# Two-layer diffusion backbone: four moves around the ends of a layer and the store of the result

### What does this kernel compute?

```python
def rms_norm(x, g):
    xf = x.astype(F32)
    y = xf * lax.rsqrt(jnp.mean(xf * xf, axis=-1, keepdims=True) + EPS)
    return (y * g.astype(F32)).astype(x.dtype)
...
    h = rms_norm(x, lw['norm1_g']) * (1 + sc1) + sh1      # start of a layer
    (aq, af_f, af_b, ai, ag, bq, bk, bv, cu, dq, dk, dv) = _split(h @ lw['w_in'], IN_SIZES)
...
    x = x + g2 * moe(h2, lw['w_router'], lw['b_router'], lw['w_eg'], lw['w_eu'], lw['w_ed'],
                     lw['w_sg'], lw['w_su'], lw['w_sd'])  # end of a layer
```

### Which lines change?

At the end of a layer VectorE copies the last rows to `Ylast` before it adds `acc_first` to `acc`, and a drain follows the adds. In layer 0 TensorE does the last pair's down products before both modulation blocks, where it did one block first. In layer 1 the shift is told known before the scaling; it was told after it. The result is stored in four parts of two chunks, each told by VectorE after its second chunk, where it was one store told at the end; in layer 1's last residual the announcements after each chunk to ScalarE are left out.

```diff
--- before.py
+++ after.py
@@ -668,9 +668,10 @@
                         sp.wait_ge(h_read, 1).then_inc(h_read, -1)
                     load_down(job_down(x), expert("w_down", slice(r, r + 1)))
             sums_back()
-            sp.wait_ge(y_ready, 1).then_inc(y_ready, -1)
-            sp.dma_start(O["yT"], xT[:, :, :]).then_inc(y_stored, 16)
-            sp.wait_ge(y_stored, 16)
+            for c in range(0, KC, 2):
+                sp.wait_ge(y_ready, 1).then_inc(y_ready, -1)
+                sp.dma_start(O["yT"][:, c:c + 2, :], xT[:, c:c + 2, :]).then_inc(y_stored, 16)
+            sp.wait_ge(y_stored, 16 * KC // 2)
 
 
         @block.gpsimd
@@ -1304,10 +1305,6 @@
                         hidden(u % 2)
                         before = (u, job_down(x)) + ends
                 v.restart(), a.restart()
-                if l == 0:
-                    sl.restart(SLOTS[1])
-                    mod_block()
-
                 def last_pair_down():
 
                     pe.wait_ge(at_ready, 2).then_inc(at_ready, -2)
@@ -1325,6 +1322,8 @@
 
                 last_pair_down()
                 if l == 0:
+                    sl.restart(SLOTS[1])
+                    mod_block()
                     mod_block()
                     mod_turned(mod_pair[0])
                 flush()
@@ -1751,6 +1750,8 @@
                                                             rstd[:, t0:t1], ALU.mult, ALU.mult)
                         last.then_inc(h_scaled, 1)
 
+                if l > 0:
+                    tell(shift_known)
                 inverse_root()
                 if l == 0:
                     modulated(*START_MODS[0])
@@ -1761,7 +1762,7 @@
                 if l == 0:
                     modulated(*START_MODS[2])
                     modulated(*START_MODS[3])
-                tell(shift_known)
+                    tell(shift_known)
                 if l > 0:
                     for m in NORM_MODS:
                         modulated(*m)
@@ -2028,6 +2029,10 @@
                             return vec.scalar_tensor_tensor(xT[:, c, P:T], o[:, P:T], mT[:, l, s, c, 1:2], xT[:, c, P:T],
                                                             ALU.mult, ALU.add)
                         take(add)
+                        if s == 5 and not squared:
+                            if c % 2:
+                                tell(y_ready)
+                            continue
                         tell(x_ready)
                         if squared and c > KC - SUMMED:
                             sum_squares(c + SUMMED - KC)
@@ -2221,12 +2226,13 @@
                 for t in range(T // HB):
                     vec.tensor_scalar(last_hot[:, HB * t:HB * t + HB], c_("jobs")[:, 0:HB], last_token, -float(HB * t),
                                       ALU.subtract, ALU.is_equal)
+                for k in range(2):
+                    out_rows(k, Ylast[:, k, :])
+                tell(last_rows_ready)
                 dve.wait_ge(first_acc_in, 16 * NT).then_inc(first_acc_in, -16 * NT)
                 for t in range(NT):
                     vec.tensor_tensor(acc[:, t, :], acc[:, t, :], acc_first[t], ALU.add)
-                for k in range(2):
-                    out_rows(k, Ylast[:, k, :])
-                tell(last_rows_ready)
+                settle()
                 if l == 0:
                     modulated(*TAIL_MODS[0])
                 for t in range(NT):
@@ -2249,7 +2255,6 @@
                 residual(5, take_sum, squared=l == 0)
                 if l == 0:
                     modulated(*TAIL_MODS[1])
-            tell(y_ready)
 
 
 _OUTS = [("yT", (P, KC, T)), ("wk", (DEPTH, P, 128)), ("wv", (DEPTH, P, 128)), ("nk", (DEPTH, P, 256)),
```

### What did one profiled run look like?

One profiled execution on the slowest core, in us unless ns is written; L12 is line 12 of the kernel. 1 busy time (PEld: TensorE's weight loads), 2 busy tenths in 40 slices (PEclk: granted clock), 3 DMA queues, 4 the chain that ended last, 5 costly groups with the idle time before them and its releaser, 6 DMA issues. The chain is left out here.

```text
span 1724.8 us, 25566 instructions
## 1 busy us (share of the span) xinstructions
PE 1575.4 (91%) x8696; PEld 948.9 (55%) x8696; DVE 538.9 (31%) x1335; ACT 406.6 (24%) x879; POOL 217.5 (13%) x178
## 2 busy tenths in 40 slices
PE   5999999999999988898779999999999899878896
PEld 2665656655555555455346656566555555545554
DVE  3056754311134111111251556542111431111114
ACT  3143335510131111111131333453001311111110
POOL 0003200000001132232100032000000012232320
PEclk8999999999999999999979999999999899999999
DMA  9613345442437999999974034416144199999994
GB/s 360 254 61 98 66 142 193 157 152 98 146 122 287 338 382 387 356 376 391 378 281 136 26 98 99 141 68 208 49 146 148 40 359 361 389 371 351 383 382 166
DMA packets 166652, 385.76 MB, mean 224 GB/s; under 512 B 20988, under 2 KB 58876, under 8 KB 166016
## 3 DMA queue, kind: packets, MB, share of 16 engines
q1 hardware_dynamic: 143024, 340.28, 53.3%
q0 software_dynamic: 16992, 24.96, 5.9%
q10 hardware_dynamic: 6512, 18.90, 3.0%
HBM read 375.42 MB, written 31.98 MB: 236 GB/s over the span
## 5 line engine op out<-in xcount | busy, mean ns | idle before, releaser
L790 PE MATMUL ab<-hT,slot 128*128 128x384 f32 x1344 | 452.9, 493 | 9.7 <-PEq L818 6.2
L790 PEld LDWEIGHTS ab<-hT,slot 128*128 128x128 f32 x1344 | 256.2, 192 | 192.6 <-issue 24.3
L790 PE MATMUL vb<-slot,arena 128*64 128x256 f32 x2560 | 305.9, 393 | 60.5 <-PEq L841 60.5
L790 PEld LDWEIGHTS vb<-slot,arena 128*64 128x64 f32 x2560 | 203.6, 141 | 145.7 <-issue 81.1
L691 POOL DMA_INDIRECT expert_sums<-arena,sum_index x72 | 112.9, 1568 | 364.3 <-POOLq L690 194.7
L2172 DVE SCALAR_TENSOR_TENSOR arena<-vb,unit_gate,arena 128x128 f32<-128x128 f32 x80 | 28.0, 351 | 379.4 <-DVEq L2171 379.4
L790 PE MATMUL ab<-slot,hT 128*128 128x384 f32 (+1 forms) x384 | 118.1, 463 | 0.0
L790 PE MATMUL vb<-nat,arena 128*64 128x512 f32 (+2 forms) x464 | 107.7, 529 | 1.8 <-PEq L966 1.2
L1461 ACT ACTIVATE con<-ab,sm 128x384 f32<-128x384 f32 x64 | 37.3, 582 | 281.2 <-ACTq L1355 281.0
L790 PE MATMUL vb<-yT,slot 128*128 128x384 f32 x288 | 103.2, 487 | 0.0
L824 PEld LDWEIGHTS ab<-con,arena 128*128 128x128 f32 x532 | 59.0, 142 | 77.9 <-issue 76.7
(11 more groups left out here) (274 smaller groups left out, 1459.2 us busy)
## 6 DMA issues: line engine op xcount, KB each, us to landing
slot<-in_w_up SPq DMA_DIRECT2D x64, 2048.0 KB
slot<-in_w_mod SPq DMA_DIRECT2D x24, 2048.0 KB
slot<-in_w_mgate SPq DMA_DIRECT2D x32, 1024.0 KB
nat<-in_w_down SPq DMA_DIRECT2D x32, 1024.0 KB, 16.9
slot<-in_w_in SPq DMA_DIRECT2D x10, 2048.0 KB
arena<-in_w_down SPq DMA_DIRECT2D x16, 1024.0 KB, 19.1
hT<-in_w_down SPq DMA_DIRECT2D x16, 1024.0 KB, 20.2
slot<-in_w_out SPq DMA_DIRECT2D x4, 2048.0 KB
```

The lines of the kernel that those rows point to most:

```text
L790: i = nc.tensor.matmul(out, lhsT, rhs, start=start, stop=stop, skip_group_check=True)
```

### How fast was the old version?

| what | before |
|---|---|
| time, median of 3 runs (range) | 1727.37 us (1725.85 to 1730.59) |
| profiled execution, its span | 1724.8 us |
| TensorE busy | 1575.4 us (91%) |
| VectorE busy | 538.9 us (31%) |
| ScalarE busy | 406.6 us (24%) |
| GpSimd busy | 217.5 us (13%) |
| DMA | 385.76 MB, mean 224 GB/s |

### Faster or slower?

The edit saved 0.67% of the run time.

| what | before | after |
|---|---|---|
| time, median (range) | 1727.53 us (1725.85 to 1730.59, 4 runs) | 1716.88 us (1716.01 to 1717.99, 4 runs) |
| span of the profiled execution | 1724.8 us | 1714.8 us |
| TensorE busy | 1575.4 us (91%) | 1577.8 us (92%) |
| VectorE busy | 538.9 us | 538.7 us |

The kernel became 10.65 us faster by the medians. The ratio is 0.9933 with a 95% interval of 0.9918 to 0.9948; a later comparison of the same two kernels gave 0.9958 (0.9944 to 0.9972), and what differed there is told further down. No engine's busy time changed by more than 0.3%. The gain is idle time taken away, so it has to be looked for between instructions.

The account below looks back on a forecast made before the run. It took three short places where TensorE or the store waits for chains of small steps to lie on the path setting the end; 4.3 + 1.5 + 2.3 = 8.1 us faster gave 1719.3 us, between 1715 and 1724.5 us.

Parts of the forecast that it names:

- Start of layer 1: Where VectorE scales eight chunks: the shift told early lets TensorE start on `w_in` sooner, counted as 4.3 us.
- End of layer 0: Copies before adds: one-hot products begin about 5 us earlier, but the second sums' load becomes the bound; only 1.5 us counted.
- End of layer 1: Adds moved behind copies: first residual some 0.8 us later, won back by dropped announcements, last residual ending about where it did.
- The store: After the last residual: with three of four parts gone ahead, 5.5 us becomes 3.2 us, counted as 2.3 us.
- The rival: Later modulation blocks delay `w_in` loads, and later second adds cost more than the store gives: about 1734 us; slower, chance 0.05.

### Why was the prediction right in direction and where it missed?

The prediction was 1719.3 us, 8.1 us faster. Measured were 1716.88 us, 10.65 us faster, and 10.0 us between the two profiled executions. That the forecast lay near was partly luck: two misses of some 3 us cancelled, and 1.7 of the 10.0 us lie in pieces that the change does not touch.

**The main cause of the gain is the early announcement of the shift at the start of layer 1, worth 7.1 of the 10.0 us.** From the start of VectorE's scaling to the first evacuated `w_in` product it took 15.13 us before and 8.02 us after, and with this one edit alone 8.26 us; alone it made the kernel 6.8 us faster (ratio 0.9963, 0.9949 to 0.9978). Over all profiles this stretch took 7.9 to 8.3 us in four with the early shift, and 13.8 to 15.1 us in three with the late one and nothing else in the wait.

Start of layer 1, forecast 4.3 us for the earlier start of TensorE. That start came 4.41 us earlier, measured from the scaling. The miss is that the step counted nothing but the wait. Before, TensorE stood idle for 4.71 us and its granted clock went to half (0.51, then 0.50), so that the first eight products began at 1.2 GHz; after, the clock stayed at 1.00. That is another 2.7 us. It was shown by itself: with useless products filling the wait and the shift as late as before, the `w_in` products began as late as before, at a clock of 1.00, and the first evacuation still came 2.73 us earlier (12.40 for 15.13 us). With layer 0's end changed alone, and so with the late shift, it came after 13.76 us, the clock being back sooner, so this part varies from 1.4 to 2.7 us. Its sign stood in the trace of before: behind the idle time the records of these products, two for each, took up to 0.98 us, where the shortest took 0.49. The prediction itself had noted, at the end of layer 0, that products behind an idle time began slowly; it did not carry that over.

End of layer 0, forecast 1.5 us, on the ground that the one-hot products begin 5 us earlier and the load of the second sums becomes the bound. Between the two first profiles it gave 2.4 us up to the first residual, of which 0.9 us were lost again up to the scaling (0.5 of them in the residuals, where TensorE's transposed sums ran at a clock of 0.60). With this end changed alone the kernel was 2.15 us faster (ratio 0.9988, 0.9977 to 0.9999). From the landing of the first sums to the first residual it took 12.7 to 13.8 us in four profiles with the old order and 10.0 to 11.5 us in four with the new, 2.5 us less on average. So the size was about right, but its ground held in one profile of four. The one-hot products did begin 5.1 us earlier, yet only three of the eight ran ahead. The fourth waits for a bank that VectorE frees behind the adds of the first sums: 4.00 us after the landing in all four, where the old order started the first product 5.04 us after it. Only in the first profile of the changed kernel did VectorE then wait for the second sums (1.57 and 1.04 us). In the other three it added them without a wait, and TensorE's remaining products, at a clock of about 0.50, came last.

End of layer 1, forecast: the second adds end 2.5 us later and the first residual starts 0.8 us later, but the dropped announcements win it back, so that the last residual ends about where it did. This step failed: counted from the cast of the last pair's index, the second adds ended 4.4 us later, the first residual came 3.1 us later (16.61 for 13.47 us), and the last one ended 3.1 us later as well. That the adds of the first sums, 3.50 us, are exposed behind the copies had been counted, though too low: an estimate from the traces for a full clock is 14.9 us to the first residual (the second copy starts 5.38 us after the cast where this order ran at a full clock, in layer 0, and 9.55 us more follow in the changed kernel), 1.4 us later and not 0.8. Two things had been put at nothing. TensorE's clock fell to 0.61 in the down products, which put the second copy at 7.06 us after the cast, and in the new order everything behind it. And in the changed kernel the gain of the dropped announcements did not come: TensorE waited for the late second adds, its transposed sums then ran at a clock of 0.68 to 0.85 and paced the eight residuals, 7.66 us for 7.68. With the store and the announcements changed alone, where TensorE keeps up, they took 6.34 us.

With the old order put back in layer 1 alone, the first residual came 13.53 us after the cast at a full clock, and the kernel took 1714.55 us beside 1727.80 for the kernel before. With the old order and the same fall of the clock in the down products it came at 14.30 us (in the kernel with the early shift alone). So 2.3 us are the order's at a clock that falls there, and 0.8 us the fall's. A fall just behind, in the first one-hot products, put it at 15.15 us in the kernel with the store and the announcements changed alone, so the clock alone can cost up to 1.7 us at this end. What the order costs at a full clock was not measured; the 1.4 us are the estimate.

The store, forecast 2.3 us, gave 2.9: from the last residual to the end 2.87 us for 5.75, and 2.86 us with the store changed alone. The size of the last part's transfer was the guess in it.

The rival, that the later modulation blocks would delay the loads of `w_in`, did not come about: TensorE's first `w_in` product followed its last transpose, with no idle time put down to a load.

Of the 10.0 us, 1.4 lie between the first evacuation of layer 1 and the cast at its end. That piece took 791.6 to 792.3 us in seven profiles of the eight, with the changed orders or without them, and 793.1 us in the profile of before, so they are not the change's.

Changed alone, the shift, layer 0's end and the store with its announcements gave 6.8, 2.15 and 6.0 us, 14.9 in sum; together, with the old order kept in layer 1, 13.3 us; with the new order there too, 10.65 us.

A second comparison of the changed kernel gave 6.1 us only (ratio 0.9958, 0.9944 to 0.9972). Its profile was 3.1 us late at the cast of the last pair's index in layer 0, before it reached anything changed: 2.0 us were lost ahead of the search for the largest scores, and 2.0 us more from there to the ranking of the experts, with TensorE's clock at 0.50 where it had been at 0.81; some of it came back before the cast. The landing was 6.9 us late; for what was added between the two I have no cause, and changed steps lie there as well. From that cast on it was 7.6 us faster than the kernel before, the first profile 9.7 us. The intervals of the two comparisons, 9.0 to 14.2 and 4.8 to 9.7 us, hardly overlap, so the total is known no better than about 5 to 14 us; of the pieces, the scaling to the first evacuation was 7.1 and 7.2 us shorter both times.

### What carries over to other kernels?

A wait of some microseconds ahead of a stage bound by TensorE can cost twice, as the 4.71 us here did: the wait, and the slower clock of the first products behind it. Read both in the trace, the idle time and the pitch of the next products, before a change is priced. An order that is right where a load lands late (copies first, adds when the load is there) can be wrong at the other place that runs the same code, where the load is early and the adds had been hidden under TensorE's products. And where an engine starts early but stops again, look for the bank it waits for: here the modulation add that frees it stood behind 3.5 us of adds that wait for a load.

### What did the runs show of the hardware?

- Eighteen products of 128 columns on constants, 4.26 us, held TensorE's clock at 1.00 through a wait that otherwise took it to 0.51, and the first evacuation behind them came 2.73 us earlier than in the kernel before, 1.4 us earlier than in another kernel with the bare wait (12.40, 15.13 and 13.76 us after the scaling's start).
- The same instructions after the same short wait (1.04 us ahead of the last pair's down products in layer 1) ran at a full clock in five profiles and fell to 0.56 to 0.66, in stretches of 2 us, in three of eight; in the old order that moved the first residual by 0.8 us (14.30 for 13.47 us after the cast). In one of the five the clock fell to 0.50 just behind, in the one-hot products after a wait of 2.04 us, while it held at 1.00 after 2.05 to 2.12 us in three others.
- In layer 0's routing the clock of the same kernel was 1.00, 0.81 and 0.51 in three stretches of 5 us in one profile, 0.81, 0.50 and 0.50 in the other. The Trainium skill, page "TensorE: Matmul & The Clock Gate", section "What's actually happening", says that the number of slow products at a kernel's start differs between runs of one kernel; these two profiles show the like in the middle of one.
- A drain with its announcement costs VectorE 0.25 us of idle time after each chunk; leaving out the announcements and telling only every second chunk made eight chunks 1.3 us shorter.
